# RWKV scan: inverting the 64x64 triangular blocks with every second head's transposes held in the other half of the partitions

**Profile.** One profiled execution on the slowest core, in us unless ns is written; L12 is line 12 of the kernel. 1 busy time (PEld: TensorE's weight loads), 2 busy tenths in 40 slices (PEclk: granted clock), 3 DMA queues, 4 the chain that ended last, 5 costly groups with the idle time before them and its releaser, 6 DMA issues. The chain is left out here.

```text
span 1793.3 us, 31190 instructions
## 1 busy us (share of the span) xinstructions
PE 1600.7 (89%) x12869; PEld 1380.5 (77%) x12869; DVE 770.5 (43%) x1242; ACT 681.3 (38%) x1093; POOL 446.9 (25%) x114
## 2 busy tenths in 40 slices
PE   3899999978769999995999999967969999997996
PEld 3788888867657878995888898847957888886885
DVE  3400115667786521145664435467455333333002
ACT  3311121157773421134664344361224455554111
POOL 1423222200013233220012233206122344444342
PEclk9899999989988999997999999988988999999999
DMA  8444411135402032126310332000021122221321
GB/s 331 154 170 165 142 61 47 35 72 135 87 24 72 1 109 80 48 76 211 68 37 27 129 126 83 1 1 3 4 96 48 71 94 94 96 101 60 117 94 47
DMA packets 31231, 153.05 MB, mean 85 GB/s; under 512 B 6664, under 2 KB 8200, under 8 KB 16656
## 3 DMA queue, kind: packets, MB, share of 16 engines
q1 hardware_dynamic: 29808, 150.62, 25.6%
q10 hardware_dynamic: 1312, 0.80, 0.2%
HBM read 129.39 MB, written 2.10 MB: 73 GB/s over the span
## 5 line engine op out<-in xcount | busy, mean ns | idle before, releaser
L215 PE MATMUL banks<-even_token_parts,even_weight_parts 128*128 128x512 f32 (+1 forms) x1296 | 235.8, 342 | 0.0
L215 PE MATMUL banks<-ffn_token_parts,ffu_weight_parts 128*128 128x512 f32 (+1 forms) x1056 | 231.3, 381 | 2.6 <-POOL ffu_weight_parts L196 2.3
L215 PEld LDWEIGHTS banks<-ffn_token_parts,ffu_weight_parts 128*128 128x128 f32 x1056 | 192.8, 189 | 40.8 <-POOL ffu_weight_parts L196 2.5
L215 PEld LDWEIGHTS banks<-even_token_parts,even_weight_parts 128*128 128x128 f32 x1296 | 198.3, 188 | 32.7 <-issue 2.9
L196 POOL TENSOR_TENSOR out_half<-weight_chunk,out_half 128x2048 fp32r<-128x2048 f32 x12 | 57.4, 4799 | 436.3 <-ACT out_half L190 432.0
L196 POOL TENSOR_TENSOR ffu_weight_parts<-weight_chunk,ffu_weight_parts 128x2048 fp32r<-128x2048 f32 x22 | 101.5, 4616 | 170.9 <-ACT ffu_weight_parts L190 170.9
L2664 PE MATMUL banks<-ffd_weight_parts,ffn_f_parts 128*128 128x512 f32 x528 | 121.9, 394 | 9.7 <-PEq L2548 9.7
L196 POOL TENSOR_TENSOR even_weight_parts<-weight_chunk,even_weight_parts 128x2048 fp32r<-128x2048 f32 x16 | 73.7, 4609 | 226.7 <-ACT even_weight_parts L190 226.7
L2664 PEld LDWEIGHTS banks<-ffd_weight_parts,ffn_f_parts 128*128 128x128 f32 x528 | 100.5, 191 | 31.1 <-issue 10.1
L215 PE MATMUL banks<-sec_token_parts,sec_weight_parts 128*128 128x512 f32 (+1 forms) x528 | 115.5, 376 | 0.3 <-PEq L268 0.3
L2617 DVE SCALAR_TENSOR_TENSOR ffn_conv<-banks,b_ffn_taps,ffn_conv 128x511 f32<-128x511 f32 (+1 forms) x88 | 61.9, 745 | 114.6 <-ACT ffn_conv L2591 111.6
(11 more groups left out here) (417 smaller groups left out, 2956.0 us busy)
## 6 DMA issues: line engine op xcount, KB each, us to landing
weight_chunk<-in_ffn_up SPq DMA_DIRECT2D x22, 1024.0 KB, 4.8
weight_chunk<-in_w_in_even SPq DMA_DIRECT2D x16, 1024.0 KB, 6.9
even_pT<-in_w_mod SPq DMA_DIRECT2D x16, 1024.0 KB, 4.9
weight_chunk<-in_w_in SPq DMA_DIRECT2D x13, 1024.0 KB, 4.9
weight_chunk<-in_w_out SPq DMA_DIRECT2D x12, 1024.0 KB, 5.2
weight_chunk<-in_w_in_odd SPq DMA_DIRECT2D x12, 1024.0 KB, 4.9
weight_chunk<-in_ffn_down SPq DMA_DIRECT2D x11, 1024.0 KB, 4.9
front_w<-in_w_mod SPq DMA_DIRECT2D x8, 1024.0 KB, 12.4
```

Of the source, the lines that this page charges most:

```text
L215: m = self.nc.tensor.matmul(o, w, env.tok[:, tp, k, a:b], start=n == 0, stop=n == 3 * KD - 1)
```

**Starting point.**

| | before |
|---|---|
| median of 3 runs | 1797.48 us (1790.16 to 1799.88) |
| the profiled execution, its time | 1795.26 us |
| the profiled execution, its span | 1793.3 us |
| mean granted TensorE clock | 0.951 |
| TensorE matmul busy | 1600.7 us (89%) |
| VectorE busy | 770.5 us (43%) |
| ScalarE busy | 681.3 us (38%) |
| GpSimd busy | 446.9 us (25%) |

**Reference program.**

```python
def _rwkv7_scan(r, w, k, v, za, zb):
    def step(S, inp):
        r_t, w_t, k_t, v_t, a_t, b_t = inp
        sa = jnp.einsum("bhij,bhj->bhi", S, a_t)
        S = S * w_t[:, :, None, :] + sa[..., None] * b_t[:, :, None, :] + v_t[..., None] * k_t[:, :, None, :]
        return S, jnp.einsum("bhij,bhj->bhi", S, r_t)
    ...
    _, ys = lax.scan(step, S0, xs)
    return jnp.moveaxis(ys, 0, 1)
```

**Change tried.** Of every second head (h = 1) the transposed matrices, T1 and `xt`, are held in the half of the partitions that its chunk does not have; X and N stay where they were. So the first product reads rows of half c and writes half c XOR h; the second reads half c XOR h and writes half c; the third reads and writes half c XOR h. The first transposes are made by TensorE (`flip`, 32 products with an identity for each batch) and a ScalarE copy, instead of by a GpSimd cut of level 0 and a VectorE addition. At the last level the third product of the heads h = 1 is brought back to half c, and their old `xt` is added by a further product with an identity, so that VectorE copies those heads and adds only the others. The addition of the identity to X of batch 0 moves between the masks (after the fifth), and TensorE's program is reordered to `flip`, `one`, then `two` and the next level's `one`.

```diff
+SIDES = ((0, 0), (1, 0), (1, 1), (0, 1))
...
-                def blocks(b, at, stationary, moving):
+                here, across = lambda c, h: c, lambda c, h: c ^ h
+
+                def blocks(at, stationary, moving, rows, out, order=TILES4):
                     for a in range(2 * FT):
-                        for c, h in DIAGONAL:
+                        for c, h in order:
                             m = nc.tensor.matmul(
-                                env.PS[half(c), (at + h) * BANK + a * HD : (at + h) * BANK + (a + 1) * HD],
-                                stationary[half(c), col(2 * a + h)], moving[half(c), col(2 * a + h)], start=True, stop=True)
+                                env.PS[half(out(c, h)), (at + h) * BANK + a * HD : (at + h) * BANK + (a + 1) * HD],
+                                stationary[half(rows(c, h)), col(2 * a + h)], moving[half(rows(c, h)), col(2 * a + h)], start=True, stop=True)
                     return m
 
+                def flip(b):
+                    pe.wait_ge(masked, PAIRS - 1 + b)
+                    pe.wait_ge(x_out[b], 1)
+                    for a in range(2 * FT):
+                        for c, h in TILES4:
+                            at = (4 * b + 2 + h) * BANK + a * HD
+                            m = nc.tensor.matmul(
+                                env.PS[half(across(c, h)), at : at + HD], home(G_X, b)[half(c), col(2 * a + h)],
+                                env.ident[half(c), half(c)], start=True, stop=True)
+                    m.then_inc(flipped[b], 1)
+
                 def one(b, lv):
-                    pe.wait_ge(cut[b], lv + 1)
+                    pe.wait_ge(cut[b], lv)
                     pe.wait_ge(x_out[b], lv)
-                    blocks(b, 4 * b, nT(b, lv), home(G_X, b)).then_inc(first[b], 1)
+                    blocks(4 * b, nT(b, lv), home(G_X, b), here, across).then_inc(first[b], 1)
 
                 def two(b, lv):
                     pe.wait_ge(t1_out[b], lv)
                     pe.wait_ge(xt_out[b], lv)
-                    if lv < LEVELS - 1:
-                        blocks(b, 4 * b, xt(b), t1(b)).then_inc(second[b], 1)
-                    blocks(b, 4 * b + 2, t1(b), xt(b)).then_inc(third[b], 1)
-
-                for lv in range(1, LEVELS):
-                    for b in range(2):
-                        one(b, lv)
+                    blocks(4 * b, xt(b), t1(b), across, here).then_inc(second[b], 1)
+                    blocks(4 * b + 2, t1(b), xt(b), across, across, SIDES).then_inc(third[b], 1)
+
+                def last(b):
+
+                    lv = LEVELS - 1
+                    pe.wait_ge(t1_out[b], lv)
+                    pe.wait_ge(xt_out[b], lv)
+                    for a in range(2 * FT):
+                        for c, h in SIDES:
+                            at = (4 * b + 2 + h) * BANK + a * HD
+                            out, rows = env.PS[half(c), at : at + HD], half(across(c, h))
+                            m = nc.tensor.matmul(out, t1(b)[rows, col(2 * a + h)], xt(b)[rows, col(2 * a + h)], start=True, stop=h == 0)
+                            if h:
+                                m = nc.tensor.matmul(out, env.ident[rows, rows], xt(b)[rows, col(2 * a + h)], start=False, stop=True)
+                    m.then_inc(third[b], 1)
+
+                for b in range(2):
+                    flip(b)
+                    one(b, 1)
+                for lv in range(1, LEVELS - 1):
                     for b in range(2):
                         two(b, lv)
+                    for b in range(2):
+                        one(b, lv + 1)
+                for b in range(2):
+                    last(b)
...
-                for lv in range(LEVELS):
+                for lv in range(1, LEVELS):
                     for b in range(2):
-                        if lv == 0:
+                        if lv == 1:
                             pool.wait_ge(masked, 4 * (b + 1))
-                        elif lv == 2:
-                            pool.wait_ge(xt_out[b], 1)
                         elif lv >= 3:
                             pool.wait_ge(first[b], lv - 2)
...
-                    if lv == 1:
+                    if lv == 2:
...
                 for lv in range(1, LEVELS):
                     for b in range(2):
+                        if lv == 1:
+                            act.wait_ge(flipped[b], 1)
+                            nc.scalar.copy(pairs(xt(b)), by_head(4 * b + 2)).then_inc(xt_out[b], 1)
                         act.wait_ge(first[b], lv)
...
-                dve.wait_ge(masked, PAIRS)
-                for b in range(2):
-                    nc.vector.tensor_tensor(tiles(home(G_X, b)), tiles(home(G_X, b)), eye(16), ALU.add).then_inc(x_out[b], 1)
-                    dve.wait_ge(cut[b], 1)
-                    nc.vector.tensor_tensor(tiles(xt(b)), tiles(nT(b, 0)), eye(16), ALU.add).then_inc(xt_out[b], 1)
+                    if p in (4, PAIRS - 1):
+                        b = p // 4 - (p == 4)
+                        dve.wait_ge(masked, 4 * (b + 1))
+                        nc.vector.tensor_tensor(tiles(home(G_X, b)), tiles(home(G_X, b)), eye(16), ALU.add).then_inc(x_out[b], 1)
...
-                        nc.vector.tensor_tensor(pairs(xt(b)), by_head(4 * b + 2), pairs(xt(b)), ALU.add).then_inc(xt_out[b], 1)
+                        old, new = pairs(xt(b)), by_head(4 * b + 2)
+                        if lv < LEVELS - 1:
+                            nc.vector.tensor_tensor(old, new, old, ALU.add).then_inc(xt_out[b], 1)
+                        else:
+                            nc.vector.tensor_tensor(old[:, :, 0], new[:, :, 0], old[:, :, 0], ALU.add)
+                            nc.vector.tensor_copy(old[:, :, 1], new[:, :, 1]).then_inc(xt_out[b], 1)
```

More of the change, by code:

```diff
@@ L2209, in stage_rwkv_core @@
         product, masked = sem("product"), sem("masked")
-        cut, first, t1_out, second, third, x_out, xt_out = ([sem(f"{n}{b}") for b in range(2)] for n in (
-            "cut", "first", "t1_out", "second", "third", "x_out", "xt_out"))
+        cut, first, t1_out, second, third, x_out, xt_out, flipped = ([sem(f"{n}{b}") for b in range(2)] for n in (
+            "cut", "first", "t1_out", "second", "third", "x_out", "xt_out", "flipped"))
         w_ready, w_out, qm_ready, qm_out, z_ready, z_out, n_ready, n_out = (
```

**After the run.** Run time stayed within half a per cent, down by 0.26%.

The changed kernel took 1791.11 us (median of 20 runs, 1783.96 to 1796.24) against 1795.79 us for the kernel before (20 runs, 1788.98 to 1801.18). The ratio is 0.9974, with a 95% interval of 0.9964 to 0.9985: about 4.7 us faster, where 19.5 us were forecast.

The account below looks back on a forecast made before the run. TensorE's products were taken to bound the inversion; 13 us from four levels, about 1.5 us from the last level and 5 us at the start made 1797.5 - 19.5 = 1778 us, 8 times in 10 between 1770 and 1787 us.

Parts of the forecast that it names:

- The bound: From level 1 to the inversion's end: TensorE sets the time, issuing block products one after another, with other engines' work hidden beneath.
- two quadrants to four, 1.87 us to 0.93 us for a product: First and second product of each level: four quadrants cut a batch from 1.87 to 0.93 us; the third keeps two.
- 3.3 us each, 13 us in all: Inversion levels: 7.9 us instead of 11.2 us per level, 3.3 us less, four times 13 us.
- The exposed ScalarE copy, 0.4 us a level: After batch 0's first product: 1.01 us copy plus 0.3 us hand-over no longer hidden behind batch 1, about 0.4 us.
- The start, 5 us: Before level 1's second product: flip and dropped cut and additions move it from about 1240 to 1233 us; counted 5 us.
- a clock that might stay low: Level 1's first short products: TensorE's clock, low after idle time, may stay low and give part of the start's gain back.
- The last level: Third product there has 96 instructions instead of 64, time taken as unchanged; only the first product's gain, about 1.5 us.
- The prediction's rival: Crosswise products: quadrants do not overlap, flips (3.7 us) and longer last product (1.9 us) add, about 1801 us; slower given 0.03.

**Why the prediction was wrong.**

**The main cause.** In two of a level's three products the change doubles the rate at which TensorE could use up its instructions, and the instructions do not come any faster. In the inversion TensorE gets them in blocks of 256 (128 weight loads, 128 matmuls), and with the change a block came every 3.55 to 4.1 us, 3.8 us on average, so a level of 384 pairs (a pair is a weight load with its matmul) took 10.9 to 11.9 us, although TensorE was busy for only 8.2 us of it; before it took 11.2 us. With a third of a level's pairs left out, the same columns streamed and the same copies made, a level took 7.71 us and the whole 1772.65 us, 0.9862 of before (0.9841 to 0.9883); the change itself was 0.9974 (0.9964 to 0.9985). With all instructions kept and 128 columns streamed in place of 64 by seven eighths of the matmuls of the first two products, the gaps of 13.7 us shrank to 1.7 us and the time did not rise (1787.2 us).

**The bound was read wrongly.** The prediction said that TensorE sets the time from level 1 on, because it issues product after product without a pause. It was so before, 3.73 us for 128 pairs. What the prediction left out was the second limit on the same engine, close beside the first: the supply, which brought 256 instructions every 3.55 to 4.1 us once TensorE had to wait for it. A level without a gap (11.20 us busy of 11.20 us) hid it, since both limits gave nearly the same time.

**The step that failed: two quadrants to four, 1.87 us to 0.93 us for a product.** As a rate of the array it was right. Within a burst, 104 weight loads came in 2.19 us, 21 ns each over a stretch in which a part is on two quadrants, and the level's TensorE busy time fell by 3.0 us. But the row from which the rate was taken was a burst too: 8 matmuls, in the masked products, where 384 matmuls take 12.5 us and TensorE waits for VectorE between. A rate over 8 instructions, or over 24, does not say what 384 pairs in a row will do. Here the prediction failed: four levels were to give 3.3 us each, 13 us in all, and together they took 45.9 us instead of 44.8 us (one 0.3 us shorter, three 0.3 to 0.7 us longer). With the quadrants taken back and all else kept, the kernel took 1793.7 us, 0.9987 of before (0.9970 to 1.0004).

**The exposed ScalarE copy, 0.4 us a level.** A copy of 1.01 us behind a product of 0.93 us was to show as a wait. In the changed kernel the gaps for instructions cover it. It did appear when they were gone: with the third of the instructions out, each level waited 0.27 us for ScalarE.

**The start, 5 us.** Flips on TensorE in place of a GpSimd cut and a slowed VectorE addition were to start level 1's second product about 7 us earlier, less 2 us for a clock that might stay low. It started at 1235.24 us instead of 1239.95 us, 4.7 us earlier, and 5.3 us earlier counted from the first masked product (21.2 us instead of 26.6 us). The size was right, in part by luck: the clock stayed at full speed (1.00 from 1226 us to the second product), and what took the place of that deduction were waits of TensorE in front of the second product, 0.5 us for VectorE, 1.0 us for GpSimd and 0.5 us for instructions. This is where the gain comes from. With every product back on two quadrants and all else kept, the second product came 23.6 us behind the first masked one, 3.0 us less than before, and there the granted clock was 0.54 over the first 2.7 us of flips. How the 3.0 us divide between the flips, the dropped cut and the moved addition no run separates.

**The last level.** Its third product was taken as unchanged. From its start to `solve` were 5.1 us instead of 3.7 us, since 192 pairs take the place of 128, again with gaps for instructions. The 1.5 us that the prediction counted for this level's first product were in the sum twice: from level 1's second product to the last level's third lie four first, four second and four third products of both batches, which are the four times 3.3 us, and level 1's first product lies ahead of that start. By its own terms the forecast was 18 us, not 19.5 us.

**The sum.** From the start of level 1's second product to `solve` the stage took 51.0 us after (1235.24 to 1286.24 us) and 48.5 us before (1239.95 to 1288.48 us). Of these 2.5 us, 1.1 us were lost in the four levels and 1.4 us in the last product. Counted from the first masked product, 5.3 us were won at the start, and the stage up to `solve` took 72.2 us instead of 75.1 us, 2.9 us less; the span fell by 2.5 us. The medians differ by 4.7 us (2.7 to 6.5 us by the interval); the traces account for the lower end, and the rest stays open. So does most of the 4 us by which the kernel with 128 columns in the first two products came out below the change.

**On the way to the slower side.** The prediction's rival, quadrants that do not overlap when rows and outputs lie crosswise, was false: the busy time of a level fell. Its price was off too: 3.7 us and 1.9 us on top of 1797.5 us are 1803 us and not 1801 us, and with every product on two quadrants the kernel took 1793.7 us, as the gain at the start stays. The danger was in another resource.

The Trainium skill, "Runtime: NRT & Kernel Launch", section "Instruction fetch mechanics", describes the instruction memory as refilled in blocks of 256 instructions, the next one fetched by a DMA queue while the current one runs; the trace agrees, with packets of 16,384 bytes and a gap after every 128 pairs. The same section calls the cost of a block's boundary mostly hidden; here the measurement differs and decides: hidden while 128 pairs take 3.73 us, and 0.5 to 1.6 us of gap at each boundary once they take 2.4 to 3.0 us.

**What to carry to other kernels.**

Before TensorE's small matmuls are sped up (four quadrants, fewer columns), count instructions as well as columns: here 128 matmuls with their weight loads took 3.8 us on average, and never under 3.55 us, when they came in a long row of matmuls, which is 30 ns a pair. Where a stage is near that, fewer and wider instructions made it faster and more quadrants did not, and a trace that shows the engine without a gap does not say how near it is. Take rates from stretches that are as long as the one to be forecast; a burst runs on what has been fetched ahead. When a sum is laid along a timeline, give every term its start and end, so that none is counted twice; and compare traces by lengths from a common mark, since here the stage's start alone moved by up to 3.2 us between them.

**What the runs showed of the hardware.**

- Gaps put down to "issue" in the middle of a product, after every 256 instructions of TensorE, 0.5 to 1.6 us long; each ended 1.2 to 1.6 us after a transfer of 16,384 bytes on the instruction queue had landed, and the next transfer began 1.2 to 1.4 us later. The transfer itself took 0.9 to 1.4 us with the DMA engines at a share of 0.02. The time is mostly in these two delays, not in the transfer.
- 64x64 matmuls of 128 columns on four quadrants could be put into those gaps at no cost: about 12 us of "issue" went, and a level took 10.9 to 11.6 us.
- VectorE's addition of the identity, with both operands in SBUF, took 1.23 us where it began 0.04 us ahead of a GpSimd multiplication, and 3.36 us where it began while such multiplications ran, before; in the changed kernel, begun while one of them was running, 2.06 us.
- Pairs of 64 columns followed each other every 29.1 ns on two quadrants and every 14 ns on four within a burst.
